# Bias and side inputs prepared ahead of the first projection, q, k and v projected in a row, and two modulation pieces dealt out later

## The edit

TensorE makes `pinT` and the four `bias` tiles ahead of the first two modulation turns, and ScalarE copies both out (the bias was copied out by VectorE). The turn of q comes after the projection of v. In the list of weights the two halves of each gate projection stand next to each other, one `ada` unit behind each pair; piece 3 takes those four places, and piece 4 goes three units ahead of the branch units and one behind them. The turn of piece 3 moves behind the gate rows, ahead of the branch products.

```diff
--- before.py
+++ after.py
@@ -149,9 +149,8 @@
         u += [("in", n, 0), ("in", n, 1), ("ada", 2, n)]
     u += [("poolw",)]
     for j in range(PAIRS):
-        for kh in range(2):
-            u += [("in", 4 + j, kh), ("ada", 3 + j // 2, 2 * (j % 2) + kh)]
-    u += [("ba", 0), ("bp", 0), ("ba", 1), ("bp", 1)]
+        u += [("in", 4 + j, 0), ("in", 4 + j, 1), ("ada", 3, j)]
+    u += [("ada", 4, 0), ("ada", 4, 1), ("ada", 4, 2), ("ba", 0), ("bp", 0), ("ba", 1), ("bp", 1), ("ada", 4, 3)]
     u += [("out", n, kh) for n in range(2) for kh in range(2)]
     for j in range(FB0 // 2):
         u += [("up", 0, j)] + [("ada", 5, j)] * (j < 4) + [("up", 1, j)]
@@ -731,19 +730,6 @@
             where[("relv",)][2] = 0
             norm_turn(0)
             where[("norm", 0, 0)][2] = where[("norm", 0, 1)][2] = 0
-            mod_turn(0)
-            mod_turn(1)
-            where[("mod", 0)][2] = where[("mod", 1)][2] = 0
-
-
-            project(("in", 0), ("q", 0), ("norm", 0))
-            project(("in", 1), ("k", 0))
-            pe.wait_ge(loaded["relrev"], 16)
-            for n in range(4):
-                o = bank_open(pe, ("bias", n))
-                bank_full(mm(o[:, :], anti, relrev[:, 2 * n:2 * n + 2, :], start=True, stop=True), ("bias", n))
-            qk_turn(0, 0)
-            project(("in", 2), ("v", 0))
             pe.wait_ge(loaded["p"], 32)
             for l in range(2):
                 o = bank_open(pe, ("pinT", l))
@@ -751,6 +737,21 @@
                     for tt in range(TT):
                         last = tr(o[:, k * S + tt * P:k * S + (tt + 1) * P], psrc[:, l, tt, k * P:(k + 1) * P], ident)
                 bank_full(last, ("pinT", l))
+                where[("pinT", l)][2] = 0
+            pe.wait_ge(loaded["relrev"], 16)
+            for n in range(4):
+                o = bank_open(pe, ("bias", n))
+                bank_full(mm(o[:, :], anti, relrev[:, 2 * n:2 * n + 2, :], start=True, stop=True), ("bias", n))
+                where[("bias", n)][2] = 0
+            mod_turn(0)
+            mod_turn(1)
+            where[("mod", 0)][2] = where[("mod", 1)][2] = 0
+
+
+            project(("in", 0), ("q", 0), ("norm", 0))
+            project(("in", 1), ("k", 0))
+            project(("in", 2), ("v", 0))
+            qk_turn(0, 0)
             qk_turn(0, 1)
             project(("in", 3), ("p", 0))
 
@@ -776,13 +777,14 @@
                             bank_full(last, ("poolF", g // 2))
                     free_direct()
                 project(("in", 4 + j), ("gate", j))
-                if j in (0, 2):
-                    mod_turn(2 + j // 2)
+                if j == 0:
+                    mod_turn(2)
                 prob_turn(j)
                 if j < PAIRS - 1:
                     scores(0, j + 1)
                 values(0, j)
             gate_rows(0)
+            mod_turn(3)
 
             for j in range(PAIRS):
                 moved(pe, "attn", 0, j)
@@ -1378,6 +1380,14 @@
             moved(act, "vec")
             fn(cact[:, :], cols("c", 0, KD), ACT.Silu).then_inc(cact_ready, 1)
             rms_std(0)
+            for l in range(2):
+                o = result(act, ("pinT", l))
+                read_out(fn(pinT[:, l], o[:, :].rearrange("p (k t) -> p k t", t=S), ACT.Copy), ("pinT", l))
+            for n in range(4):
+                o = result(act, ("bias", n))
+                s = o[:, :].rearrange("p (e k) -> p e k", e=2)
+                fn(biasT[:, 2 * n:2 * n + 2, 0:S], s, ACT.Copy)
+                read_out(fn(biasT[:, 2 * n:2 * n + 2, S:TRI], s[:, :, P:S], ACT.Copy), ("bias", n))
             split_to(1)
             moved(act, "mod", 0)
             act.wait_ge(*acol_ready.after(0))
@@ -1390,9 +1400,6 @@
             qk_stats(0)
             for tt in range(TT):
                 copy_out(("v", 0, tt), v[:, tt, :])
-            for l in range(2):
-                o = result(act, ("pinT", l))
-                read_out(fn(pinT[:, l], o[:, :].rearrange("p (k t) -> p k t", t=S), ACT.Copy), ("pinT", l))
             for tt in range(TT):
                 copy_out(("p", 0, tt), pin[:, tt, :])
             o = result(act, ("poolT",))
@@ -1780,12 +1787,6 @@
 
 
             qk_rows(0)
-            for n in range(4):
-                o = result(dve, ("bias", n))
-                s = o[:, :].rearrange("p (e k) -> p e k", e=2)
-                V.tensor_copy(biasT[:, 2 * n:2 * n + 2, 0:S], s)
-
-                read_out(V.tensor_copy(biasT[:, 2 * n:2 * n + 2, S:TRI], s[:, :, P:S]), ("bias", n))
             qk_gains(0)
             for n in range(4):
                 moved(dve, "bias", n)
@@ -1818,12 +1819,14 @@
                                          cols("pool_scale", 2 * g, 2)[:, :, None].broadcast_to([P, 2, S]), ALU.mult), key)
             for j in range(PAIRS):
                 probabilities(j)
-                if j in (0, 2):
-                    modulation(2 + j // 2)
+                if j == 0:
+                    modulation(2)
                 if j < PAIRS - 1:
                     biased_scores(j + 1)
                 attn_out(0, j)
-            gemv_to(20)
+            gemv_to(16)
+            modulation(3)
+            gemv_to(19)
             for n in range(2):
                 dve.wait_ge(*sig_ready.after(n))
             for n in range(2):
@@ -1835,6 +1838,8 @@
                     moved(dve, "ba", n, tt)
                     moved(dve, "bp", n, tt)
                     V.tensor_tensor(ga, ga, gp, ALU.add).then_inc(*merged_ready.mark(n, tt))
+                if n == 0:
+                    gemv_to(20)
             modulation(4)
             for q in range(4):
                 last = turned(("merged", 0, q // 2), ah[:, 2 * q:2 * q + 2, :], al[:, 2 * q:2 * q + 2, :], q)
```

## The program it belongs to

```python
c_act = jax.nn.silu(c)
mod = c_act @ ada_w[l] + ada_b[l]
shift1, scale1, gate1, shift2, scale2, gate2 = jnp.split(mod, 6, axis=-1)
h = rms_norm(x, norm1_g[l]) * (1 + scale1) + shift1
q, k, v, p, g_attn, g_pool = jnp.split(h @ w_in[l], split_at, axis=-1)
q, k = rms_norm(heads(q), ...), rms_norm(heads(k), ...)
attn = softmax_attention(q, k, v, bias=rel_bias[t5_bucket(distance)])
pool = multiscale_pool(p) @ pool_w[l] * pool_scale[l]
merged = sigmoid(g_attn) * (attn @ w_branch_attn[l]) + sigmoid(g_pool) * (pool @ w_branch_pool[l])
x = x + gate1 * (merged @ w_out[l])
h2 = rms_norm(x, norm2_g[l]) * (1 + scale2) + shift2
u_g, u_v = jnp.split(causal_dwconv(h2 @ w_up[l]), 2, axis=-1)
x = x + gate2 * ((silu(u_g) * u_v) @ w_down[l])
```

## The kernel as it stood

| what | before |
| --- | --- |
| time, median of 3 runs | 2061.86 us (2056.5 to 2062.35) |
| profiled execution, its own time | 2064.87 us |
| its span in the trace | 2063.1 us |
| TensorE busy | 1915.0 us (93%) |
| VectorE / ScalarE busy | 1521.9 us (74%) / 1241.1 us (60%) |
| chain that ended last | PE 62%; DVE 18%; DMA 10%; ACT 7%; issue 3% |
| weight unit of w_in, 1024 KB, issue to landing, median | 5.2 us |
| skewed bias rows (`relrev`), issued by GpSimd at 22.53 us, issue to landing | 9.7 us |
| TensorE busy in 20 to 30, 30 to 40, 40 to 50 us | 5.76, 3.57, 5.30 us |
| granted clock there | 1.00, 0.57, 0.58 |
| TensorE busy in 70 to 80 us, granted clock | 4.54 us, 0.66 |

### Profiler output for the unedited kernel

How to read it: one execution, slowest core, us unless ns; L and a number is a source line. 1 busy time by engine, 2 the same in 40 slices (tenths; PEclk the granted TensorE clock), 3 DMA queues, 4 the chain that set the end, 5 groups by cost and what they waited for, 6 DMA issues and landing times.

```text
span 2063.1 us, 23549 instructions
## 1 busy us (share of the span) xinstructions
PE 1915.0 (93%) x9301; PEld 1571.1 (76%) x9301; DVE 1521.9 (74%) x1670; ACT 1241.1 (60%) x1467; POOL 34.6 (2%) x59
## 2 busy tenths in 40 slices
PE   3889899989999999899799999999999999999997
PEld 2676799868778887687587877778778787887775
DVE  6774788556655544566588888888889888898985
ACT  2352555446554444465377777777777777776764
POOL 1000000000000000000200000000000000000100
PEclk8999999999999999899799999999999999999999
DMA  9563765574355555252499999999999999999992
GB/s 354 203 247 140 238 211 185 189 205 157 115 171 184 185 183 183 86 180 102 147 368 351 375 369 349 367 344 391 374 353 377 345 387 343 381 369 362 371 346 104
DMA packets 198568, 551.42 MB, mean 267 GB/s; under 512 B 8706, under 2 KB 44546, under 8 KB 198320
## 3 DMA queue, kind: packets, MB, share of 16 engines
q1 hardware_dynamic: 193568, 532.58, 71.1%
q0 software_dynamic: 4208, 15.99, 2.4%
q10 hardware_dynamic: 672, 1.25, 0.2%
HBM read 541.90 MB, written 12.08 MB: 269 GB/s over the span
## 4 chain that ended last, share of the span: by engine, by line
PE 62%; DVE 18%; DMA 10%; ACT 7%; issue 3%; SPq 0%; ACTq 0%; DVEq 0%
PE main L518 56%; DVE wlo L1662 10%; DMA raw<-in_moe_w 8%; ACT whi L1306 3%; PE X L518 2%; PE Y L518 2%; DMA raw<-in_w_in 1%; DVE work L1685 1%; PE Y L1023 1%; DVE gl L2121 1%; DMA raw<-in_ada_w 1%; ACT xn L1337 1%; DVE al L1653 1%; ACT gh L1564 0%; ACT work L1572 0%
## 5 line engine op out<-in xcount | busy, mean ns | idle before, releaser
L1662 DVE TENSOR_TENSOR wlo<-raw,whi 128x1024 fp32r<-128x1024 f32 x946 | 1108.7, 1221 | 277.6 <-ACT whi L1306 274.6
L1306 ACT ACTIVATE whi<-raw 128x1024 fp32r<-128x1024 f32 x946 | 946.3, 1053 | 496.7 <-PE main L518 274.0
L518 PE MATMUL main<-whi,al 128*128 128x512 f32 x1504 | 600.9, 400 | 40.5 <-DVE wlo L1662 13.8
L518 PE MATMUL main<-wlo,ah 128*128 128x512 f32 x1504 | 592.3, 394 | 0.0
L518 PE MATMUL main<-whi,ah 128*128 128x512 f32 x1504 | 592.2, 394 | 0.0
L518 PEld LDWEIGHTS main<-whi,al 128*128 128x128 f32 x1504 | 286.6, 191 | 114.4 <-issue 33.8
L518 PEld LDWEIGHTS main<-whi,ah 128*128 128x128 f32 x1504 | 286.2, 190 | 61.3
L518 PEld LDWEIGHTS main<-wlo,ah 128*128 128x128 f32 x1504 | 286.9, 191 | 57.4
L518 PE MATMUL main<-whi,gl 128*128 128x512 f32 x560 | 224.0, 400 | 11.5 <-DVE wlo L1662 11.5
L518 PE MATMUL main<-whi,gh 128*128 128x512 f32 x560 | 221.0, 395 | 0.0
L518 PE MATMUL main<-wlo,gh 128*128 128x512 f32 x560 | 221.0, 395 | 0.0
(11 more groups left out here) (264 smaller groups left out, 1256.1 us busy)
## 6 DMA issues: line engine op xcount, KB each, us to landing
raw<-in_moe_w SPq DMA_DIRECT2D x338, 1024.0 KB, 7.2
raw<-in_dense_w SPq DMA_DIRECT2D x42, 1024.0 KB, 5.0
raw<-in_w_in SPq DMA_DIRECT2D x40, 1024.0 KB, 5.2
raw<-in_ada_w SPq DMA_DIRECT2D x24, 1024.0 KB, 7.0
raw<-in_w_up SPq DMA_DIRECT2D x22, 1024.0 KB, 5.2
raw<-in_w_down SPq DMA_DIRECT2D x11, 1024.0 KB, 5.0
raw<-in_w_o SPq DMA_DIRECT2D x8, 1024.0 KB, 5.1
raw<-in_ple_gate_w SPq DMA_DIRECT2D x8, 1024.0 KB, 5.1
```

The costliest lines, as they stand in the source:

```text
L518: ins = nc.tensor.matmul(out, lhsT, rhs, start=start, stop=stop)
L1306: fn(whi[:, s, half], raw[:, r, half], ACT.Copy).then_inc(sem, 1)
L1662: last = V.tensor_tensor(wlo[:, s, half], raw[:, r, half], whi[:, s, half].bitcast(F32), ALU.subtract)
```

## Timing with the edit

The kernel needs nearly the same time, 0.23% more.

| | before | after |
| --- | --- | --- |
| time, median | 2062.04 us | 2065.61 us |
| ratio, 95% interval | | 1.0023 (1.0013 to 1.0034) |
| in us, the ratio's excess times 2062.04 | | +4.7 (+2.7 to +7.0) |
| span of the profiled execution | 2063.1 us | 2063.2 us |

A forecast was written before the change was run, and what follows sets the result against it. TensorE was taken to set the end where the change acts, except where it waits for weights. The terms -7 - 4 + 2 + 12 + 1.5 + 3 gave about +7 us, so 2068 us, range 2057 to 2078.

The forecast's parts named there:

- The start of the branch products: Ahead of the branch products: their first two units wait for VectorE's late sums, so TensorE starts 12 us later, at 188.
- A lower clock after that wait: Behind the late start of the branch products: TensorE loses 1 or 2 us more at a lowered clock, summed as 1.5.
- The output projection: In the output projection: the wait for late weights meets the second unit and not the third, about 3 us more.
- The front: At the start: v comes next without the bias, about 7 us gained; bias copies ahead of ScalarE's first split cost 2.
- The gate projection's weights: At the fifth projection, as predicted: its adjacent halves let the transfer that held ScalarE and TensorE land earlier, about 4 us gained.
- Nothing later gives it back: Behind the output projection: the sum of about +7 us stays to the end, as TensorE stays the bound.

## Review

### Why the prediction was right on the direction and a little high on the size

It forecast 2068 us in 2057 to 2078, most likely slower by over 0.3%. Measured were 2065.61 against 2062.04, ratio 1.0023 (1.0013 to 1.0034): slower, inside the range, but by less than 0.3%, the outcome that was given one chance in three. The largest loss and its cause were right; that the whole sum fits the trace is partly luck, as the last point of this section shows.

**The main cause** of the slowdown is that the weights of the branch products are fetched late, since VectorE gives back their slots late. Each weight unit can be fetched only when the unit four places ahead of it has been consumed. With the new list the first branch unit follows the last `ada` unit of piece three by four places, and the second follows the first `ada` unit of piece four. VectorE sums both only behind its last attention copy, with the turn of piece three on TensorE in between, and a transfer of 5.06 us comes behind the second. So the branch products started 14.5 us after the last attention values and not 2.7. With the list and TensorE's program left as changed, and only those sums moved into the 9 us in which VectorE sat idle ahead of the copy, that distance fell to 4.4 us and the kernel took 2055.5 us, 11.5 us less by the ratios. That one wait is more than the whole slowdown; without it the change is a gain of 0.33% (0.19 to 0.46). How much of this gain is the new list's, the times don't tell: the preparation at the front alone, on the old list, already gave 0.28% (0.16 to 0.39).

**The start of the branch products, forecast as +12 us:** measured +11.8. One reading under it was wrong: it took the sum that VectorE makes at 174.77 in the kernel before for the last unit of piece three. By the old list and by `gemv_to(20)` it is the last unit of piece four; that a unit of piece three stands in this place is new. The delay comes out the same, as in both kernels it is the first sum behind the last attention copy. Of the transfer behind the sums, the Trainium skill (DMA: Bandwidth & Descriptors, Anatomy of one DMA — SWDGE (gpsimd) path) says that one issued by GpSimd costs about 2 us plus its bytes at 436 GB/s; for 1 MB that is an estimate of 4.4 us. The trace has 5.06 for this one, issued by SyncE; the measurement counts.

**A lower clock after that wait, forecast as 1 to 2 us:** from its first branch product to the output projection TensorE took 2.2 us more, 34.58 where it was 32.41; with the sums made early, and so no wait, it took 32.49. In this view of the changed kernel (stretch, busy us of PE, PEld, DVE, ACT and POOL, then the granted clock, DMA share, GB/s) the wait and what follows it are seen:

```profile
165.00:180.00 15.00, 6.05 (x28) 4.61 (x28) 9.71 (x17) 4.06 (x4) 0.00 (x0) 0.61 0.66 222
...
180.00:190.00 10.00, 10.00 (x22) 4.29 (x21) 2.07 (x3) 0.00 (x0) 0.00 (x0) 0.91 0.23 87
```

A mean of 0.61 and 0.91 is a mixture of the two levels, 1.2 and 2.4 GHz, behind a stretch in which TensorE was busy for 6 of 15 us. The Trainium skill (TensorE: Matmul & The Clock Gate, What's actually happening) has the same two levels, the lower one when the engine has been idle; the trace agrees.

**The output projection, forecast as +3 us:** mis-sized, it was +5.0. The step was right that the second output unit now gets its slot only with the first output product, but the only price it names is the transfer. The unit also has to be split by ScalarE and VectorE behind it: TensorE sat idle for 3.6 us until 221.53, and the 72 products that followed took 18.24 us, where at the pace of the v projection before (10.91 us for 48) they would take 16.4. In the kernel before TensorE had no idle time among these products at all: the late third unit was in the chain by way of VectorE. With the last unit of piece four put ahead of the branch units, beside the early sums, this span went from 36.1 to 30.9 us.

**The front, forecast as -7 for v and +2 for the later start:** counted from the first projection v had its 7.0 us. The start cost 2.7, as the bias tiles, made at a clock of 0.66 from 30 to 40 us, kept ScalarE from its first split until 40.00. About 1.4 of these belong to this one execution: in the traces of the three other kernels with the same front (the front alone, and the two with the sums made early) the clock there was 0.83, the bias products took 5.15 to 5.40 us and not 6.61, and the first projection started at 45.89 to 46.10 and not 47.41. Overlooked was what the last two bias tiles did for v. Timeline of TensorE before, bias products:

```profile
68.29 1.88 PE L518 MATMUL main<-work,consts 128*128 128x512 f32 x4
75.64 3.80 PE L518 MATMUL main<-work,consts 128*128 128x512 f32 x4 [5.46 <-DVE work L1737]
```

Behind the idle 5.46 us they ran at half the pace of the first two, and v behind them took 10.91 us. In the changed kernel v itself came first after 4.41 idle us and took 12.76. So of the forecast 5 us only 2.4 were left behind v. Of the front alone a trace kept a lead of 2 us; its time was 5.8 us (3.3 to 8.0) below that of the kernel before.

**The gate projection's weights, forecast as -4 us:** measured -4.7 (a lead of 2.4 us at the first scores became one of 7.1 at the next projection). With the front alone, on the old list, it is absent: there a transfer of 13.20 us stays in the chain. (The prediction says the fifth projection; by the list the late transfer belongs to the sixth, `("in", 5)`, the second of the gates.)

**Not in the forecast:** 3.3 us more of lead between there and the last values, which ran from 129.53 to 173.49 before and from 122.47 to 163.12 after. The 56 products behind the wait took 12.01 us and not 13.56, and a later stretch lost the 16 products of the turn of piece three (11.98 us for 13.67). The prediction priced this turn where it arrives, with 2.4 us, and not where it leaves.

**"Nothing later gives it back":** up to the experts that is nearly so: 8.6 us at the first product of the up projection became 7.5 at routing, near 1020 us (with the list and the late turn alone, 14.1 became 13.0). That the 7.5 is just what the prediction's terms add up to is luck: the front gave 2.6 us too little and the output projection cost 2.0 too much, against the 3.3 that were not in the forecast and the 1.1 given back. The timed difference is 4.7 us, with 7.0 at the edge of its interval, and in the two profiled executions it shrank to 0.1. The stretch from routing to the end took 1045.6 us in the trace before and 1038.2 in the one after. In the traces of the four other kernels (the front alone, the list and the late turn alone, the early sums, and these with the unit moved) it took 1041.8, 1041.9, 1041.6 and 1042.3, though they came to it at 1015.4, 1030.5, 1009.6 and 1008.4. This speaks for scatter from one execution to the next and against an expert stage that gives time back. The trace's 7.5 holds scatter of its own, the 1.4 us at the first projection; without them it is about 6, inside the interval of the times. Whether 1 or 2 us beyond this are regained on average was not settled.

### What to carry to other kernels

In a ring of buffers with one fixed order, moving a unit also moves the release of the unit that stands a ring's length behind it. For every unit that a stage needs at once, look up which unit frees its slot, which engine consumes that one, and what stands ahead of it in that engine's program: a consumer off the critical path then sets the start of the stage. Here the wait was mended by letting that engine do the work in idle time it already had, with the order of the weights left alone.

### What the runs showed of the hardware

Behind the idle stretch ahead of v the lower clock was paid by whatever came first, so taking small work out from between a gap and a large stage moved that price onto the stage. Before, two bias tiles paid it (3.80 us, where two tiles took 1.88 ahead of the gap, with a granted clock of 0.66 from 70 to 80 us), and v took 10.91 us; in the four traces with the new front v came first behind the gap and took 12.64 to 14.06 us, with a granted clock of 0.83 from 70 to 80 us in the changed kernel. How much it costs changes from one execution to the next: the same eight bias records took 6.61, 5.40, 5.40 and 5.15 us in these four traces. The other surprise is how much one execution's expert stage can differ, 1038.2 to 1045.6 us over six traces of code that is the same there; a change of 5 us can't be read off the ends of two traces, only off the stretch where it acts, and there to about 1 or 2 us.
